# Half-size products, seven in place of eight, in the up blocks of a two-layer MLP, with mixed activations made once a layer and unrolled loops

**Profiler page.** One profiled execution on the slowest core, in us unless ns is written; L12 is line 12 of the kernel. 1 busy time (PEld: TensorE's weight loads), 2 busy tenths in 40 slices (PEclk: granted clock), 3 DMA queues, 4 the chain that ended last, 5 costly groups with the idle time before them and its releaser, 6 DMA issues.

```text
span 2154.8 us, 27916 instructions
## 1 busy us (share of the span) xinstructions
PE 2131.7 (99%) x10212; PEld 1850.7 (86%) x10222; DVE 1291.5 (60%) x1848; ACT 837.9 (39%) x1174; POOL 1.4 (0%) x6
## 2 busy tenths in 40 slices
PE   9999999999999999999999999999999999999998
PEld 8878878878888888888888888888888888888887
DVE  8888785768665645656454455765435655553545
ACT  6776464645443313224222223443312234222222
POOL 0000000000000000000000000000000000000000
PEclk9999999999999999999999999999999999999999
DMA  5323212222232233232333323222333233333332
GB/s 181 116 100 108 88 60 79 79 84 98 79 101 86 98 101 104 97 108 88 108 103 103 103 93 108 89 79 90 106 99 106 87 110 106 98 98 107 99 106 79
DMA packets 59512, 211.68 MB, mean 98 GB/s; under 512 B 6736, under 2 KB 7120, under 8 KB 59280
## 3 DMA queue, kind: packets, MB, share of 16 engines
q1 hardware_dynamic: 59040, 208.83, 29.6%
q0 software_dynamic: 224, 1.31, 0.2%
q10 hardware_dynamic: 144, 0.12, 0.0%
HBM read 208.14 MB, written 2.10 MB: 98 GB/s over the span
## 4 chain that ended last, share of the span: by engine, by line
PE 83%; DVE 3%; ACT 1%; issue 1%; DVEq 0%; ACTq 0%
PE bank L690 24%; PE bank L691 24%; PE bank L692 24%; PE bank L685 2%; PE bank L686 2%; PE bank L687 2%; PE bank L870 1%; PE bank L862 1%; ACT arena L1255 0%; PE bank L940 0%; PE bank L938 0%; PE bank L939 0%; DVE w_lo L1423 0%; PE bank L843 0%; PE bank L950 0%
## 5 line engine op out<-in xcount | busy, mean ns | idle before, releaser
L1423 DVE TENSOR_TENSOR w_lo<-w_raw,w_hi 128x1024 fp32r<-128x1024 f32 x387 | 463.8, 1214 | 681.2 <-ACT w_hi L1030 680.1
L1030 ACT ACTIVATE w_hi<-w_raw 128x1024 fp32r<-128x1024 f32 x387 | 400.0, 1046 | 836.6 <-PE bank L692 805.9
L690 PE MATMUL bank<-h_hi,w_hi 128*128 128x512 f32 x1788 | 681.3, 381 | 2.3 <-DVE arena L1462 1.1
L691 PE MATMUL bank<-h_lo,w_hi 128*128 128x512 f32 x1788 | 677.7, 379 | 0.0
L692 PE MATMUL bank<-h_hi,w_lo 128*128 128x512 f32 x1788 | 677.7, 379 | 0.0
L690 PE MATMUL bank<-y_hi,w_hi 128*128 128x512 f32 x1048 | 398.9, 381 | 5.4 <-DVE y_lo L1467 3.4
L691 PE MATMUL bank<-y_lo,w_hi 128*128 128x512 f32 x1048 | 397.7, 380 | 0.0
L692 PE MATMUL bank<-y_hi,w_lo 128*128 128x512 f32 x1048 | 397.7, 379 | 0.0
L690 PEld LDWEIGHTS bank<-h_hi,w_hi 128*128 128x128 f32 x1788 | 337.9, 189 | 53.3 <-issue 3.9
L691 PEld LDWEIGHTS bank<-h_lo,w_hi 128*128 128x128 f32 x1788 | 338.0, 189 | 48.7 <-issue 1.4
L692 PEld LDWEIGHTS bank<-h_hi,w_lo 128*128 128x128 f32 x1788 | 337.9, 189 | 48.0
(11 more groups left out here) (241 smaller groups left out, 1518.6 us busy)
## 6 DMA issues: line engine op xcount, KB each, us to landing
w_raw<-in_stream SPq DMA_DIRECT2D x389, 512.0 KB, 3.3
x<-in_x_t SPq DMA_DIRECT2D x8, 256.0 KB, 6.6
out_t<-x SPq DMA_DIRECT2D x8, 256.0 KB, 2.2
arena<-in_consts POOLq DMA_DIRECT2D x1, 1024.0 KB, 5.5
w_raw<-in_stream SPq DMA_DIRECT2D x2, 256.0 KB, 4.2
arena<-in_positions POOLq DMA_DIRECT2D x1, 256.0 KB, 6.1
vec_t<-in_vecs ACTq DMA_DIRECT2D x1, 112.5 KB, 3.1
ident<-in_consts SPq DMA_DIRECT2D x1, 64.0 KB, 6.5
```

What stands on the lines that cost most here:

```text
L690: pe.matmul(out, w_hi[:, slot, w], streamed(a_h), start=first, stop=False)
L691: pe.matmul(out, w_hi[:, slot, w], streamed(a_l), start=False, stop=False)
L1030: A.activation(w_hi[:, slot, w], w_raw[:, slot, w], ACT.Copy).then_inc(hi_ready, 1)
L1423: V.tensor_tensor(w_lo[:, slot, w], w_raw[:, slot, w], w_hi[:, slot, w].bitcast(F32), ALU.subtract).then_inc(lo_ready, 1)
```

**Old kernel.**

| | before |
|---|---|
| time, median of 3 | 2156.46 us (2156.32 to 2157.38) |
| span of the profiled execution | 2154.8 us |
| TensorE matmul busy | 2131.7 us (99%), 10212 instructions |
| weight loads busy (overlap the matmuls) | 1850.7 us (86%) |
| VectorE busy | 1291.5 us (60%) |
| ScalarE busy | 837.9 us (39%) |
| DMA | 211.68 MB, mean 98 GB/s |
| chain that ended last | PE 83%, DVE 3%, ACT 1%, issue 1% |
| `w_lo` remainder of a chunk, VectorE | 387 of 1214 ns |
| `w_hi` rounding of a chunk, ScalarE | 387 of 1046 ns |
| idle of TensorE ahead of L690 matmuls and loads, put down to issue | 6.3 us in 16 places |

**Task.**

```python
def hybrid_layer(x, ...):
    h = rmsnorm(x, norm_mix)
    proj = h @ w_in                                  # 1024 x 8192
    ...
    x = x + merged @ w_o
    h2 = rmsnorm(x, norm_mlp)
    return x + jnp.square(jax.nn.relu(h2 @ w_up)) @ w_down   # w_up 1024 x 4096
```

**Modification.** Fourteen up blocks (both of quarters 1 to 3 and the second of quarter 0, in two layers) are computed by a scheme of seven half-size products in place of eight: channels in (2 halves of 512), channels out (2 of 256) and tokens (2 of 256) are halved. Each of the seven places uses one weight operand of 512 x 256 (one chunk of 128 x 1024 words) on one activation operand of 512 x 256, so 24 matmuls of 256 columns in three parts each. Three weight operands (B11, B21, B22) are chunks of the stream; four (T1 to T4) are combinations that VectorE makes in the raw ring. The four mixed activation operands are made once a layer by a `mix` step, which stands ahead of the first up block, and split into hi and lo. ScalarE copies partial sums from bank to bank or to SBUF (`seeds`), and VectorE joins them in the evacuation. All loops over halves, quarters and stream chunks are unrolled. The first up block of quarter 0 and everything outside the up blocks are computed as before.

```diff
+B11, T1, T2, B21, T3, B22, T4 = range(7)
+SEVEN = (B11, T1, T2, B21, T3, B22, T4)
+
+
+MIX_AT = 4 * SEQ
...
+        if args.get("seven"):
+            chunks = len(SEVEN)
+            incs = {**incs, "vec": 5, "seeds": 4}
+        if kind == "mix":
+            incs = {**incs, **({"a_lo": 3} if args["part"] else {"a_lo": 1, "act_out": DT // 2})}
...
-    def up(stats=False):
-        return [s("up", 4, 1, stats, j=0), s("up", 4, 1, j=1)]
+    def up():
+        return [s("up", 0, 1, j=0, seven=True), s("up", 0, 1, j=1, seven=True)]
+
+    def first_up():
+
+        return [s("mix", part=0), s("mix", part=1), s("up", 4, 1, True, j=0, led=True), s("up", 0, 1, j=1, seven=True)]
...
-    rest = [Loop("half", 2, [s("cc", 4, 1), s("cu", 4, 1), s("cb", 4, 1), s("ga", 4, 1)]),
-            s("merge", 4, 1, j=0), s("merge", 4, 1, j=1), *last_product(4, "m", "mlp"),
-            Bind("quarter", 0, [*up(True), *down()]), Loop("quarter", QUARTERS - 2, [*up(), *down()], 1)]
+    def rest():
+        return [*(Bind("half", n, [s("cc", 4, 1), s("cu", 4, 1), s("cb", 4, 1), s("ga", 4, 1)]) for n in range(2)),
+                s("merge", 4, 1, j=0), s("merge", 4, 1, j=1), *last_product(4, "m", "mlp"),
+                Bind("quarter", 0, [*first_up(), *down()]),
+                *(Bind("quarter", n, [*up(), *down()]) for n in range(1, QUARTERS - 1))]
...
+    working = [step for step, _ in flat(items) if step.chunks]
+    for step, after in zip(working, working[1:]):
+        if step.args.get("seven"):
+            after.args["led"] = True
+    return items
...
+        steps = [(step.chunks, bool(step.args.get("seven"))) for step, _ in flat(items)]
+        for chunks, seven in steps + [(AHEAD, False)]:
+            if not seven:
+                for _ in range(chunks):
+                    self.operand.append((None, len(self.raw_slot), None))
+                    free[load()] = len(self.operand)
+                continue
+            first, done = len(self.raw_slot), len(self.operand)
+            slots = [load() for _ in range(4)]
+
+            for slot, last in zip(slots, (T4, T3, B22, T3)):
+                free[slot] = done + last + 1
+            self.operand += [(place, first, self.groups) for place in SEVEN]
+            self.groups += 1
+        self.n_raw = len(self.raw_slot)
...
-            rounds = (n_chunks + AHEAD) // RING
-            with sp.Fori(1, rounds) as r:
-                for slot in range(RING):
-
-                    sp.wait_ge(lo_ready, r * RING + (slot - RING + 1))
-                    sp.dma_start(w_raw[:, slot, :], stream[r * RING + slot, :, :])\
-                        .then_inc(raw_loaded[slot], 16)
-            for c in range(rounds * RING, n_chunks + AHEAD):
-                sp.wait_ge(lo_ready, c - RING + 1)
-                sp.dma_start(w_raw[:, c % RING, :], stream[c, :, :]).then_inc(raw_loaded[c % RING], 16)
+            for c in range(RING, chunks.n_raw):
+                slot = chunks.raw_slot[c]
+                sp.wait_ge(lo_ready, chunks.raw_free[c])
+                sp.dma_start(w_raw[:, slot, :], stream[c, :, :]).then_inc(raw_loaded[slot], 16)
...
+            def tokens(row):
+
+                return row.rearrange("p (a b) -> p b a", a=2)
+
+            def seven_products(step):
+
+                set_ = begin_turn()
+                first, lent, sum_, last = (bank[set_ + n] for n in range(4))
+                early_t, late_t = slice(0, SEQ // 2), slice(SEQ // 2, SEQ)
+
+                def of_quarter(k_half, t):
+                    return lambda part, k: h_both[:, part, 4 * k_half + k, t]
+
+                def of_mixed(n):
+                    return lambda part, k: mixed[:, part, n, k, :]
+
+                plan = ((first, of_quarter(0, early_t), True, 0, None), (lent, of_mixed(0), True, 0, 0),
+                        (sum_, of_mixed(1), False, 1, 1), (first, of_quarter(1, early_t), False, 1, None),
+                        (sum_, of_mixed(2), False, 3, 2), (last, of_mixed(3), False, 3, 3),
+                        (sum_, of_quarter(1, late_t), False, 4, None))
+                for place, (to, tile, fresh, seeds, mix) in enumerate(plan):
+                    slot = (T.fixed["chunk"] + place) % RING
+                    pe.wait_ge(lo_ready, T.value("chunk", place + 1))
+                    if mix is not None:
+                        pe.wait_ge(a_lo, T.mark["mix", min(mix, 1)] + max(mix, 1))
+                    if seeds:
+                        pe.wait_ge(seeded, T.value("seeds", seeds))
+                    for k in range(DT // 2):
+                        for n in range(2):
+                            w = slice(k * SEQ // 2 + n * P, k * SEQ // 2 + n * P + P)
+                            out = to[:, n * SEQ // 2:(n + 1) * SEQ // 2]
+                            begin, end = fresh and k == 0 and n == 0, k == DT // 2 - 1
+                            pe.matmul(out, w_hi[:, slot, w], tokens(tile(0, k)), start=begin, stop=False,
+                                      skip_group_check=True)
+                            pe.matmul(out, w_hi[:, slot, w], tokens(tile(1, k)), start=False, stop=False,
+                                      skip_group_check=True)
+                            mm = pe.matmul(out, w_lo[:, slot, w], tokens(tile(0, k)), start=False, stop=end,
+                                           skip_group_check=True)
+                    if place < len(plan) - 1:
+                        mm.then_inc(chunk_used, 1)
+                    else:
+                        mm.then_inc(bank_ready, 4)
+
+            def mix(step):
+                T.mark["mix", step.args["part"]] = T.value("a_lo")
+
+            def up(step):
+                if step.args.get("seven"):
+                    seven_products(step)
+                else:
+                    of_h(step)
...
+        def raw_of(T, n):
+
+
+            place, raw, group = chunks.operand[T.fixed["chunk"] + n]
+            at = {None: 0, B11: 0, T1: 0, T2: 0, B21: 3, T3: 1, B22: 2, T4: 0}[place]
+            made = {T1: 1, T3: 2, T2: 3, T4: 4}.get(place)
+            return raw + at, made and 4 * group + made
...
+            def round_ahead(n, slot):
+                raw, made = raw_of(T, n)
+                if made:
+                    act.wait_ge(combined, made)
+                else:
+                    act.wait_ge(raw_loaded[chunks.raw_slot[raw]], 16 * chunks.raw_loads[raw])
+                w = slice(0, used_columns(T, n))
+                A.activation(w_hi[:, slot, w], w_raw[:, chunks.raw_slot[raw], w], ACT.Copy).then_inc(hi_ready, 1)
+
             def split_ahead(step):
                 opened = part_before[0] == "open"
                 if step.chunks:
                     part_before[0] = step.args.get("part")
+                if step.args.get("seven") and step.args.get("led"):
+                    seeds(0)
                 for n, slot in [next_slot(T)] if runs_ahead(step) else split_slots(T, step):
 
 
@@ -1022,12 +1144,30 @@
                         wait(act, bank_ready, T.value("turn", 0, 4))
                     else:
                         act.wait_ge(chunk_used, T.value("used", n - RING + 1))
-                    loaded = 16 * ((T.fixed["chunk"] + n) // RING + 1)
-                    for _, var, per in T.loops:
-                        loaded = var * (16 * per["chunk"] // RING) + loaded
-                    act.wait_ge(raw_loaded[slot], loaded)
-                    w = slice(0, used_columns(T, n))
-                    A.activation(w_hi[:, slot, w], w_raw[:, slot, w], ACT.Copy).then_inc(hi_ready, 1)
+                    round_ahead(n, slot)
+                    if step.args.get("seven"):
+                        seeds(n - RING + 1)
+
+            def seeds(used):
+
+
+                set_ = 4 * (T.fixed["turn"] % 2)
+                first, lent, sum_, last = (bank[set_ + n][:, :] for n in range(4))
+                for at, out, src in ((1, sum_, first), (2, kept(T, 0), lent), (3, last, sum_), (5, kept(T, 1), sum_)):
+                    if at == used + 1:
+                        act.wait_ge(chunk_used, T.value("used", at))
+                        A.activation(out, src, ACT.Copy).then_inc(seeded, 1)
+
+            def mix(step):
+                part = step.args["part"]
+                if part == 0:
+                    for k in range(DT // 2):
+                        A.activation(early[:, k, :], x[:, k, SEQ // 2:SEQ], ACT.Copy,
+                                     scale=gain_column(step, k)).then_inc(act_out, 1)
+                for n in range(2):
+                    act.wait_ge(vec, T.value("vec", 4 * n + 4))
+                    A.activation(mixed[:, 0, 2 * part + n], mixed_raw[:, 2 * part + n, :]
+                                 .rearrange("p (a b) -> p a b", a=DT // 2), ACT.Copy).then_inc(a_hi, 1)
...
+                if step.args.get("seven"):
+                    n = AHEAD + step.chunks
+                    act.wait_ge(bank_ready, T.value("turn", 4, 4))
```

(176 more changed lines are left out.)

32 lines of the change are left out of this document (15 added, 17 removed).

**Predicted.** The prediction took TensorE to bound the kernel (2131.7 of 2154.8 us busy). It summed 2156.5 + 15 (pairs) + 24 (quarters 0) - 3 (unrolling) to about 2192 us, and predicted 2190 us, range 2162 to 2212.

**After the run.**

| | before | after |
|---|---|---|
| median time | 2156.92 us (4 runs) | 2209.3 us (2208.57 to 2210.66, 4 runs) |
| span of the profiled execution | 2154.8 us | 2207.2 us |
| mean granted TensorE clock | 0.997 | 0.983 |

What follows compares the result with a forecast made beforehand.

Steps and rivals of the forecast that it cites:

- What a block of seven costs on TensorE: Up blocks: 168 matmuls of 256 columns, 0.111 us apart, 18.7 us instead of 20.7; fourteen blocks would return 28 us.
- The stop in the pairs: Quarters 1 to 3: seed copied at 30.4 us, wanted at 24.0; TensorE stalls 6.5 us, +2.4 a pair, +15 us in all.
- VectorE's load behind it: Per block about 22 us of VectorE against 18.7; in quarters 1 to 3 free at 20.3 us, evacuation to 22.9.
- Quarter 0: B11, T1, T2 late, seed near 40 us after the pair's start; second block ends about 12 us later, twice, +24 us.
- The mixing: Quarter 0: 16 half-width passes and four remainders, about 14 us of VectorE, ahead of the next block's weights, reciprocal and evacuation.
- Unrolling: Unrolled loops may return 3 us of TensorE's issue gaps.

**Why the prediction was right on the direction and 17 us short on the size.**

The kernel became 52 us slower because TensorE, which had no gap in the up blocks before, now stands still once in every pair of up blocks and twice in quarter 0, and runs at half its clock behind all of the stops but one of 2.1 us. It waits for copies and weights that VectorE and ScalarE have ready too late. By the trace of the changed kernel the stops are 6 x 6.15 us in quarters 1 to 3 and 7.0 + 2.1 + 7.1 + 3.0 us in the two quarters 0, 56 us in all; the fourteen blocks have about 25 us less to multiply (a pair that ran almost free took 38.3 us with 0.5 us of stops, so 37.8 against 41.4 for two plain blocks, seven times 3.6); what is left, 52 - 56 + 25 = 21 us, is the slow clock. The trace sizes it by itself: TensorE worked at a granted clock of 0.50 for 27 us in the six pairs and for 13.5 us in the seven-product blocks of the two quarters 0, and half of the 41 us, 20 us, is the price.

- **What a block of seven costs on TensorE.** Predicted: matmuls of 256 columns 0.111 us apart, 18.7 us a block instead of 20.7. Right: at full clock they start 0.111 us apart in the changed kernel, new weights for each, and a pair with 0.5 us of stops took 38.3 us. The Trainium skill, "TensorE: Matmul & The Clock Gate", section "Back-to-back issue gap", gives N/2.4 + 2.5 ns for a matmul alone; for 256 and 512 columns that is 109 and 216 ns, and this trace agrees within 3 ns (111 and 216). For a sustained stream the same section gives 131 ns at 512 columns; here the stream ran at 216 ns, and the measurement decides.

- **The stop in the pairs.** Predicted: ScalarE copies the second block's seed only behind all `y_hi` of the first, at 30.4 us, where TensorE wants it at 24.0, a stop of 6.5 us. Right, within half a microsecond: the copy ended at 1960.43, 30.3 us after the pair's start, and the stop was 6.15 us. With the copy alone moved ahead of `y_hi` the kernel took 2190.8 us, 18.5 us less. The Trainium skill, "PSUM — Partial Sum Buffer", section "Engine vs sequencer instructions", states that ScalarE's queue is strictly first in, first out. The trace agrees: the copy's source was complete 8 us before it began, and ScalarE sat idle in front of it, waiting for VectorE on behalf of `y_hi`.

- **VectorE's load behind it.** Predicted: a chain through the first and third combination ends at 20.3 us and holds up evacuation, scaling and squares. Right: VectorE began the evacuation 20.6 us after the pair's start, 1.9 us behind TensorE. With the combinations left out the stop fell from 6.15 to 3.5 us and the kernel took 2183.9 us. With the copy moved and the combinations kept a stop of 3.2 us was left, now for T3's remainder; with both done it was 0.5 us, and the kernel took 2152.3 us. So order and load together make the stop, about half each. It isn't VectorE's total that is too long (busy 32.4 us of the pair's 46.6) but its work around the end of the first block, 20.4 us out of 21.9 without room for what TensorE waits for.

- **The step that was missing: the clock.** The sum took stops at their length alone and put the clock behind them at nothing. In the changed kernel TensorE worked at a granted clock of 0.50 (1.2 GHz) for 2.9 to 5.7 us behind each stop of 6.15 us, so that in the longest case the 24 matmuls of a place took 5.3 us instead of 2.7. A pair lost 4.6 us on the average and not 2.4, 28 us in six pairs where 15 were predicted. That idleness is the cause was shown by filling the stop with 54 useless matmuls: the clock stayed at 1.00, the pairs took 43.85 us, and the kernel 2195.7 us, 13.6 us less although the seed came no sooner. The Trainium skill, "TensorE: Matmul & The Clock Gate", section "HAM oscillation — how this bites in real kernels", warns that waits between bursts of matmuls make each burst begin at the slow clock; the trace agrees, with the 0.50 behind all six stops of 6.15 us. Without the combinations one stop of 3.5 us out of six left the clock at 1.00. The clock behind the stops is what the sum lacked.

- **Quarter 0.** Predicted: each ends 12 us later, since B11, T1, T2 and the seed come late behind the mixing, the seed near 40 us after the start. The seed was right: it was copied 39.2 us after the start in the second layer, and five places were left behind it. The size came out (54.5 us instead of 42.3, and 24.5 us less for the program with the second block of quarter 0 plain), partly by luck: a seed at 40 us and five places of 2.66 us give 11 us and not 12, and the measured stretch behind the seed holds 1.7 us of slow clock that the prediction didn't have. The first wait was not foreseen. B11's remainder was ready in time, at 1854.8. The second block began at 1863.1 because it waited for the bank of the statistics, which ScalarE reads for the root only after it has rounded T2, and T2 waited for the third combination. This stop of 7.1 us was gone when the combinations were left out, but then the stop for the seed grew from 3.0 to 5.7 us: the seed stands behind the same root, and its time sets the end. Without the combinations that end came 6.2 us sooner. The mixing took 11.5 us of VectorE and not 14; beside plain blocks it cost TensorE nothing (no wait of TensorE in quarter 0 with the block plain and the mixing kept). How much of the late seed is due to it is open, as no run had the block of seven without the mixing.

- **Unrolling.** Predicted: 3 us back. Wrong: the unrolled kernel with plain blocks took 2156.95 us, ratio 1.0001 (0.9991 to 1.0011). The prediction read 6.3 us of idle time in 16 places, put down to issue, as gaps of TensorE. They are those of the weight loads, which run beside the matmuls; no matmul of these blocks waited for issue, and the unrolled kernel shows the same 6.3 us in 16 places.

The predicted sum of 2192 us thus missed 13 us of clock in the pairs and 3 us for the unrolling, most of its 17 us.

**What to carry to other kernels.**

When work is moved off an engine that never waits onto others, walk the program order of the helpers through one block, since an early result (here a copy of 0.58 us) that stands behind a late one in the same queue is as late as that one. Add to each stop of TensorE what its clock costs afterwards, read from the stretch behind it: here 1.5 to 3 us on top of stops of 3 to 6 us, and nothing in one case. And where the change saves 2 us a block, look where the helpers' added passes fall (here eight of about 1.2 us: three remainders, four combinations, one scaling): VectorE had time left over the pair, but none around the end of a block, where TensorE needed its results.

**What the runs showed of the hardware that was not expected.**

- Stops of one length had different prices. Behind six stops of 6.15 us TensorE worked 2.9 to 5.7 us at half its clock, and the pairs took 45.3 to 46.6 us. Behind six stops of 3.2 us, with the seed copied early, it worked 3.4 us (two pairs, 42.5 us) or about 6 us (four pairs, 43.8 us) at half its clock. Of six stops of 3.5 us, without the combinations, one left the clock at 1.00 (41.25 us), behind two TensorE worked 3.4 us at half its clock (42.9 us) and behind three 5.5 us (43.9 us). A stop of 0.5 us left the clock alone in all six pairs.
- Useless matmuls into a bank that is free made the program faster: 324 of them, 36 us of TensorE work, for 13.6 us less, without any other change.
- The trace named `y_lo` on VectorE as the releaser of the stop in the pairs. It was the seed copy on ScalarE, which ended 0.1 us before TensorE went on; moving that copy alone ended that wait.
